# Eight row transfers of the second trunk, issued by GpSimd behind its block copies instead of by ScalarE

## The chip, the cores and the metric

The kernel runs on one core of a Trainium2 chip. The metric is the device time of one execution in microseconds (us), the median of the runs. TensorE is PE in the profile, VectorE is DVE, ScalarE is ACT, GpSimd is POOL and SyncE is SP. A `q` behind the name of an engine (ACTq, POOLq) marks what its sequencer issues, such as the start of a transfer.

## The reference, cut to what matters

One layer of an encoder is applied to two inputs of 512 tokens, the two trunks: RMSNorm, neighbourhood attention with 16 heads, RMSNorm, and a mixture of 16 experts that each choose 64 tokens of a trunk. Only the first line of this cut concerns the change.

```python
def rmsnorm(x, g):
    ms = jnp.mean(xf * xf, axis=-1, keepdims=True)     # a sum of squares per token
    return xf * lax.rsqrt(ms + EPS) * g

def trunk(x, ...):
    u = rmsnorm(h, norm_mix_g[i])
    mix = neighbourhood_attention(u, na_w_qkv[ia], na_rpb[ia], na_w_o[ia])
    h = h + mix
    u = rmsnorm(h, norm_ffn_g[i])
    h = h + expert_choice_ffn(u, router_w[i], moe_w_gate[i], moe_w_up[i], moe_w_down[i])
    return rmsnorm(h, final_norm_g)

y_prompt, y_sample = trunk(x_prompt, ...), trunk(x_sample, ...)
```

## The kernel before

The kernel first does the attention of trunk 0 (the first 210 us or so), then that of trunk 1, then the experts, which take the larger part of the time. Each engine has one program in one fixed order, written out by hand; semaphores join them. There is no scheduler.

The attention of a trunk is done in four groups of four heads: `first_group`, `second_group`, `third_group`, `last_group`, one function of each name on each engine. The weights come in pairs of 1 MB through four slots. ACT makes the high half of each pair (`next_high`, which ends in `high`, L913), DVE the rest (`rest_pair`, L1437), and PE multiplies with both. `project_v` on PE makes the values: its first call in the third group makes v0 in PSUM bank 0 and v1 in bank 1, its second call makes v2 again in bank 0 and v3 again in bank 1 (L2173 with the high half of the weights, L2180 with the rest). Before it opens a bank it waits until the job before in that bank has been copied out, and for v0 to v3 it is ACT that copies, by `copy_v` (L962).

In the first three groups the probabilities of a head are turned by blocks: DVE turns 32x32 blocks in place (`STREAM_TRANSPOSE`, L1525), and 16 copies of 32x256 elements for each head move the blocks to where they belong. `SCALAR_MOVES` splits them between ACT (`move_pt`, L950) and GpSimd (its own `move_pt`, L746). Its keys (g, p) are the group of heads and the pair of heads in it. PE's `values` (L2290) waits for both engines' copies. In groups 0 and 2 GpSimd also issues four transfers, `shift_v`, behind the copies of the first pair (L758 and L759).

The second trunk needs the sums of squares of its 512 rows of `x`. They are made during the attention of trunk 0, from eight pieces of 128 rows and 512 columns, 256 KB each. There is one buffer for them, `piece`. Piece n+1 may be loaded only when piece n has been squared (`piece_done`), and squared only when it has landed (`piece_in`). All of it was done by ACT: `next_piece(n)` squares piece n-1 (L988) and issues piece n (L992). The nine calls stand in ACT's programs of the first three groups. Piece 3 is issued before ACT's `move_pt` of pair (1, 1), and `next_piece(4)` and `next_piece(5)` stand one behind the other after it, in front of `split_ot(A, 1, 1)` (L968).

DVE adds the pieces up and GpSimd overwrites the buffer with ones (L778), both when the eight squares are done.

Of the kernel before, what the change touches and what calls it, by code (L numbers as in the profile page):

```python
# [21 lines left out]
ACT = mybir.ActivationFunctionType  # L22
AX = mybir.AxisListType

P = 128
D = 1024
T = 512
# [58 lines left out]
ROUTER_BANKS = (2, 6)  # L86
SPLIT_ORDER = [*range(KC // 2, KC), *range(KC // 2)]
PIECES = 2 * TILES
IDLE_BANK = 2
Q_PARTS = 4  # L90
K_PARTS = 2
# [98 lines left out]
def encoder_kernel(nc, x, x_t, g_mix, g_ffn_col, g_ffn, g_fin, w_qkv, bias, w_o, router_w, w_gate, w_up, w_down, identity, y):  # L190
# [5 lines left out]
    with ExitStack() as ctx:  # L196
        def sb(name, shape, dt=F32):
            return ctx.enter_context(nc.sbuf_tensor(name, shape, dt))

        def sem(name):  # L200
            return ctx.enter_context(nc.semaphore(name))
# [8 lines left out]
        gf_col = sb("gf_col", [P, KC])  # L210
        ssq = sb("ssq", [P, 28 + PIECES])
        var = sb("var", [P, 28])
# [8 lines left out]
        with ExitStack() as attended:  # L221
            piece = attended.enter_context(nc.sbuf_tensor("piece", [P, D // 2], F32))
# [134 lines left out]
        piece_in, piece_done = sem("piece_in"), sem("piece_done")  # L357
# [135 lines left out]
        def wait_copied(eng, b, g, job):  # L493

            bank, before = turn(b, g, job)
            eng.wait_ge(free[bank], before + 1)
# [11 lines left out]
        def head_count(b, g):  # L508
            return HEADS * b + GROUP * g
# [217 lines left out]
        def _(pool):  # L727
# [12 lines left out]
            def move_pt(A, g, p):  # L740

                at = pool_moves(A)
                for half in range(PAIRED):
                    pool.wait_ge(pt_dve, A + half + 1)
                    for n in range(SCALAR_MOVES[g, p][half], MOVES):
                        nc.gpsimd.tensor_copy(*block_of(n, half)).then_inc(pt_carried, 1)  # L746
                        at += 1
                        pool.wait_ge(pt_carried, at)

            def shift_v(b, g):  # L750

                of = g % SHARED
                if of:
                    pool.wait_ge(voff_in, 32 * (GROUPS * b + g))
                else:
                    wait_copied(pool, b, g, "v2")
                    wait_copied(pool, b, g, "v3")
                pool.dma_start(v_off_all[0:HD, of, :, :], v_all[HD:P, of, 0:TILES - 1, :]).then_inc(voff_in, 16)  # L758
                pool.dma_start(v_off_all[HD:P, of, :, :], v_all[0:HD, of, 1:TILES, :]).then_inc(voff_in, 16)  # L759

            def move_blocks(b):
                for g, p in SCALAR_MOVES:
                    move_pt(head_count(b, g) + PAIRED * p, g, p)
                    if g % SHARED == 0 and p == 0:
                        shift_v(b, g)
                        shift_v(b, g + 1)

            nc.gpsimd.memset(v[:, 0, 0:P], 0.0).then_inc(zeros_done, 1)
            nc.gpsimd.memset(ones_of[0], 1.0).then_inc(zeros_done, 1)
# [6 lines left out]
            move_blocks(0)  # L776
            pool.wait_ge(piece_done, PIECES)
            nc.gpsimd.memset(ones_of[1], 1.0).then_inc(zeros_done, 1)  # L778
# [130 lines left out]
        def _(act):  # L909
# [25 lines left out]
            def exponentials(A, hh):  # L935
                act.wait_ge(nmx_done, A + hh + 1)
                for i in range(TILES):
                    nc.scalar.activation(scores[hh % 2][:, i, :], scores[hh % 2][:, i, :], ACT.Exp, bias=nmx[:, hh % 2, i:i + 1],  # L938
                                         accum_out=psum_row[:, hh % 2, i:i + 1]).then_inc(exp_done, 1)
# [12 lines left out]
            def cast_qk(b, g, what, m):  # L952
                if what == "k" and m == 1:
                    act.wait_ge(free[K_BANK], jobs_before(b, g, K_BANK))
                else:
                    wait_copied(act, b, g - 1 if g else None, f"{what}{m}")
                nc.scalar.copy(qk_part(what, m, 0), unsplit(what, m)).then_inc(qk_cast, 1)
# [12 lines left out]
            def next_high(b, g, last_job, what, of):  # L970

                if last_job is not None:
                    wait_full(act, b, g, last_job)
                n = pair_number(b, what, of)
                high(n // SLOTS, n % SLOTS)
# [5 lines left out]
                    act.wait_ge(ssq_xa, 1)  # L981
                square(0, xh, i, arena[:, 0, :], ssq_xa)

            def next_piece(n):

                if n:
                    act.wait_ge(piece_in, 16 * n)
                    nc.scalar.activation(piece[:, :], piece[:, :], ACT.Square, accum_out=ssq[:, 27 + n:28 + n]).then_inc(piece_done, 1)  # L988
                if n < PIECES:
                    if n:  # L990
                        act.wait_ge(piece_done, n)
                    act.dma_start(piece[:, :], x[T + n // 2 * P:T + (n // 2 + 1) * P, n % 2 * (D // 2):(n % 2 + 1) * (D // 2)]).then_inc(piece_in, 16)  # L992

            def split_x(n):

# [46 lines left out]
            def k_made(b, g):  # L1042
                act.wait_ge(full[K_BANK], jobs_before(b, g, K_BANK))
# [7 lines left out]
            def first_group(b):  # L1051
                A = head_count(b, 0)
                exponentials(A, 0)
                exponentials(A, 1)
                if b == 0:
                    cast_qk(b, 0, "q", 1)
                k_made(b, 0)
                next_high(b, 0, None, "k", 1)
                cast_qk(b, 0, "k", 1)
                copy_v(b, 0, 0)  # L1060
                copy_v(b, 0, 1)
                group_values(b, 0)
                next_high(b, 0, "v3", "w", 0)
                next_high(b, 0, "v3", "q", 2)
                if b == 0:
                    next_piece(0)
                cast_qk(b, 1, "q", 0)
                split_ot(A, 0, 0)
                exponentials(A, 2)
                exponentials(A, 3)  # L1070
                cast_qk(b, 1, "k", 0)
                move_pt(A + PAIRED, 0, 1)
                if b == 0:
                    next_piece(1)
                next_high(b, 0, "q1", "k", 2)
                split_ot(A, 0, 1)

            def second_group(b):
                A = head_count(b, 1)
                exponentials(A, 0)  # L1080
                exponentials(A, 1)
                cast_qk(b, 1, "q", 1)
                cast_qk(b, 1, "k", 1)
                next_high(b, 1, None, "v", 2)
                move_pt(A, 1, 0)
                split_ot(A, 1, 0)
                next_high(b, 1, "w7", "v", 3)
                if b == 0:
                    next_piece(2)
                exponentials(A, 2)  # L1090
                exponentials(A, 3)
                if b == 0:
                    next_piece(3)
                move_pt(A + PAIRED, 1, 1)
                cast_qk(b, 2, "q", 0)
                cast_qk(b, 2, "k", 0)
                if b == 0:
                    next_piece(4)
                    next_piece(5)
                split_ot(A, 1, 1)  # L1100
                next_high(b, 1, "q1", "w", 1)

            def third_group(b):
                A = head_count(b, 2)
                exponentials(A, 0)
                exponentials(A, 1)
                cast_qk(b, 2, "q", 1)
                copy_v(b, 2, 0)
                k_made(b, 2)
                next_high(b, 2, None, "q", 3)  # L1110
                cast_qk(b, 2, "k", 1)
                copy_v(b, 2, 1)
                group_values(b, 2)
                next_high(b, 2, "v3", "k", 3)
                next_high(b, 2, "v3", "w", 2)
                if b == 0:
                    next_piece(6)
                    next_piece(7)
                next_high(b, 2, "w7", "w", 3)
                split_ot(A, 2, 0)  # L1120
                exponentials(A, 2)
                exponentials(A, 3)
                move_pt(A + PAIRED, 2, 1)
                cast_qk(b, 3, "q", 0)
                cast_qk(b, 3, "k", 0)
                if b == 0:
                    next_piece(8)
                split_ot(A, 2, 1)

            def last_group(b):  # L1130
# [302 lines left out]
        def _(dve):  # L1433
# [28 lines left out]
            def mean_square(c):  # L1462

                cols = slice(TILES * c, TILES * (c + 1) if c < 3 * TRUNKS else TILES * c + 1)
                if c < TRUNKS:
                    dve.wait_ge(piece_done, PIECES)
                    halves = ssq[:, 28:28 + PIECES].rearrange("p (i a) -> p i a", a=2)
                    nc.vector.tensor_reduce(ssq[:, cols], halves, AX.X, ALU.add).then_inc(ssq_xd, 1)
# [649 lines left out]
        def _(pe):  # L2118
# [403 lines left out]
            def idle_products(n):  # L2522
                for _ in range(n):
                    nc.tensor.matmul(bank(IDLE_BANK)[:, (TILES - 1) * P:TILES * P], v[:, 0, 0:P], v[:, 0, 0:P], start=True, stop=True)

# [254 lines left out]
```

## Time and profile before

| what | us |
|---|---|
| median of 3 runs (1513.92 to 1514.67) | 1514.42 |
| the profiled execution, its own time | 1513.21 |
| its span, first to last instruction | 1511.4 |
| PE busy | 1496.6 (99%) |
| DVE busy | 1335.3 (88%) |
| ACT busy | 1283.8 (85%) |
| POOL busy | 443.9 (29%) |

The times of all rows below are from the start of the span. What lies around the span is 1.8 us. A row of the timeline gives the start, the duration, the engine, the line and the operation; the bracket behind it gives how long the engine had been idle and who ended that. Matmuls overlap in these rows: they start every 0.227 us although each shows 0.39 us.

### The profile page before, as it was taken

To read this page: it belongs to the slowest core of one execution; us is meant where nothing else is said; L and a number is where in the kernel's file an instruction comes from. 1 tells how busy PE (TensorE), PEld (TensorE's weight loads), DVE (VectorE), ACT (ScalarE), POOL (GpSimd) and SP (SyncE) were. 2 spreads that over 40 slices of the span, in tenths; PEclk is the share of its full clock that TensorE was granted. 3 is DMA by queue.
4 is the path that set the end of the run, shared out by engine and by line. 5 is a ranking of instruction groups with operands and counts; after the bars stand their busy time and mean duration, and the time that the engine had idled before them with its cause. 6 is when DMAs were issued, how large, how long until landed. Compare 5 with 4: busy or idle time off the path is not lost.

```text
span 1511.4 us, 21957 instructions
## 1 busy us (share of the span) xinstructions
PE 1496.6 (99%) x7514; PEld 1212.0 (80%) x7514; DVE 1335.3 (88%) x1415; ACT 1283.8 (85%) x1611; POOL 443.9 (29%) x354
## 2 busy tenths in 40 slices
PE   9999999999999999999999999999999999999997
PEld 8888888878864888888888888888888888888876
DVE  7776887787864999999999999999999999999988
ACT  6777766676653799999999999999999999999997
POOL 0434203252222224232332423224232322520103
PEclk9999999999999999999999999999999999999999
DMA  9615447333575999999999999999999999999998
GB/s 351 210 71 179 150 166 267 98 126 126 188 260 217 399 420 393 416 401 398 410 403 410 394 407 401 396 412 397 409 392 396 413 397 407 397 410 382 391 394 345
DMA packets 156023, 498.57 MB, mean 330 GB/s; under 512 B 11008, under 2 KB 36736, under 8 KB 155968
## 3 DMA queue, kind: packets, MB, share of 16 engines
q1 hardware_dynamic: 144624, 461.54, 77.9%
q0 software_dynamic: 10048, 34.22, 7.4%
q10 hardware_dynamic: 1296, 2.10, 0.4%
q8 instruction: 32, 0.52, 0.1%
q14 instruction: 23, 0.19, 0.0%
HBM read 473.70 MB, written 20.97 MB: 327 GB/s over the span
## 4 chain that ended last, share of the span: by engine, by line
PE 82%; ACT 5%; DVE 5%; issue 3%; DMA 2%; POOL 2%; SPq 0%; POOLq 0%; ACTq 0%; DVEq 0%
PE ps L2124 71%; PE ps L2173 4%; PE ps L2180 2%; ACT w_high L1286 2%; POOL arena L746 2%; DVE w_rest L1437 1%; ACT arena L950 1%; PE ps L2442 1%; PE ps L2224 1%; DMA raw<-w_gate 1%; PE ps L2290 1%; DVE arena L1511 1%; ACT arena L1257 1%; DVE arena L1534 1%; DMA u_rows<-arena 1%
## 5 line engine op out<-in xcount | busy, mean ns | idle before, releaser
L1437 DVE TENSOR_TENSOR w_rest<-raw,w_high 128x2048 fp32r<-128x2048 f32 x212 | 479.9, 2294 | 36.9 <-ACT w_high L1286 25.1
L1286 ACT CAST w_high<-raw 128x2048 fp32r<-128x2048 f32 x184 | 352.1, 1915 | 17.6 <-PE ps L2124 14.7
L2124 PE MATMUL ps<-w_high,xt_high 128*128 128x512 f32 x984 | 305.2, 390 | 0.7 <-DVE w_rest L1437 0.6
L2124 PE MATMUL ps<-w_rest,xt_high 128*128 128x512 f32 x984 | 304.3, 389 | 0.0
L2124 PE MATMUL ps<-w_high,xt_rest 128*128 128x512 f32 x984 | 304.3, 389 | 0.0
L2124 PEld LDWEIGHTS ps<-w_high,xt_high 128*128 128x128 f32 x984 | 184.1, 188 | 41.6 <-DVE w_rest L1437 2.4
L1437 DVE TENSOR_TENSOR w_rest<-early,w_high 128x2048 fp32r<-128x2048 f32 x90 | 204.4, 2287 | 13.4 <-ACT w_high L1286 13.3
L2124 PEld LDWEIGHTS ps<-w_high,xt_rest 128*128 128x128 f32 x984 | 184.7, 188 | 38.5
L2124 PEld LDWEIGHTS ps<-w_rest,xt_high 128*128 128x128 f32 x984 | 184.7, 188 | 38.4
L1437 DVE TENSOR_TENSOR w_rest<-raw_more,w_high 128x2048 fp32r<-128x2048 f32 x92 | 206.0, 2275 | 4.7 <-ACT w_high L1286 4.7
L870 POOL DMA_INDIRECT h_rows<-xh,rows x15 | 109.2, 7280 | 303.8 <-ACT xh L1268 303.8
L1257 ACT COPY arena<-arena 32x256 f32<-32x256 f32 x464 | 187.3, 404 | 10.6
L1286 ACT CAST w_high<-early 128x2048 fp32r<-128x2048 f32 x90 | 172.3, 1915 | 10.9 <-PE ps L2124 8.9
L1286 ACT CAST w_high<-raw_more 128x2048 fp32r<-128x2048 f32 x92 | 175.8, 1912 | 2.9 <-PE ps L2124 1.9
L827 POOL DMA_INDIRECT xh<-u_rows,aff x60 | 137.4, 2291 | 78.1 <-DVE v L1941 50.0
L746 POOL COPY arena<-arena 32x256 f32<-32x256 f32 x184 | 103.4, 562 | 179.7 <-DVE arena L1525 169.4
L2124 PE MATMUL ps<-ut_high,w_high 128*128 128x512 f32 x240 | 95.5, 398 | 0.2 <-DVE w_rest L1586 0.2
L861 POOL TENSOR_TENSOR xh<-xh,grow 128x1024 f32<-128x1024 f32 x15 | 36.2, 2410 | 197.7 <-DVE w_rest L1437 192.1
L2124 PE MATMUL ps<-ut_rest,w_high 128*128 128x512 f32 x240 | 93.6, 390 | 0.0
L2124 PE MATMUL ps<-ut_high,w_rest 128*128 128x512 f32 x240 | 93.5, 390 | 0.0
L938 ACT ACTIVATE arena<-arena,nmx 128x256 f32<-128x256 f32 x128 | 63.4, 497 | 30.1 <-DVE nmx L1515 29.5
L950 ACT COPY arena<-arena 32x256 f32<-32x256 f32 x200 | 80.9, 404 | 9.3 <-DVE arena L1525 4.8
(323 smaller groups left out, 2471.3 us busy)
## 6 DMA issues: line engine op xcount, KB each, us to landing
raw<-w_down SPq DMA_DIRECT2D x64, 1024.0 KB, 9.1
raw<-w_gate SPq DMA_DIRECT2D x62, 1024.0 KB, 8.0
raw<-w_up SPq DMA_DIRECT2D x62, 1024.0 KB, 9.8
raw_more<-w_down SPq DMA_DIRECT2D x32, 1024.0 KB
early<-w_down SPq DMA_DIRECT2D x32, 1024.0 KB, 8.0
raw_more<-w_gate SPq DMA_DIRECT2D x31, 1024.0 KB
raw_more<-w_up SPq DMA_DIRECT2D x31, 1024.0 KB
early<-w_gate SPq DMA_DIRECT2D x31, 1024.0 KB, 9.9
```

The costliest lines, as they stand in the source:

```text
L746: nc.gpsimd.tensor_copy(*block_of(n, half)).then_inc(pt_carried, 1)
L827: pool.indirect_dma_start(xg[:, t * SPAN:(t + 1) * SPAN], None, u_pieces, at).then_inc(gathered, 16)
L861: nc.gpsimd.tensor_tensor(tokens, tokens, weights, ALU.mult).then_inc(rows_scaled, 1)
L870: pool.indirect_dma_start(h_dram, bass.IndirectOffsetOnAxis(ap=rows[:, e:e + 1], axis=0), ys, None, compute_op=ALU.add).then_inc(scattered ...
L938: nc.scalar.activation(scores[hh % 2][:, i, :], scores[hh % 2][:, i, :], ACT.Exp, bias=nmx[:, hh % 2, i:i + 1], accum_out=psum_row[:, hh % ...
L950: nc.scalar.copy(*block_of(n, half)).then_inc(pt_moved, 1)
L1257: nc.scalar.copy(to_chunks[columns, :, tokens], from_blocks[tokens, :, columns]).then_inc(turn_step[h], 1)
L1286: nc.scalar.copy(w_high[:, i % SLOTS, :], src).then_inc(high_done, 1)
L1437: nc.vector.tensor_tensor(w_rest[:, j, :], src, w_high[:, j, :].bitcast(F32), ALU.subtract).then_inc(rest_done, 1)
L2124: done = nc.tensor.matmul(out, lhs, rhs, start=start and part == 0, stop=stop and part == 2)
L2173: nc.tensor.matmul(out[i], tokens[:, at], w_high[:, j:j + SHARED, kc * GC:(kc + 1) * GC], start=kc == 0 and tokens is ut_high, stop=False)
L2180: last = nc.tensor.matmul(out[i], ut_high[:, at], w_rest[:, j:j + SHARED, kc * GC:(kc + 1) * GC], start=False, stop=kc == KC - 1)
```

## The change

GpSimd issues the eight transfers, by a new function `load_piece`. The table `PIECES_BEHIND` says behind the block copies of which pair of heads: piece 0 behind (0, 0), 1 behind (0, 1), 2 behind (1, 0), 3 to 5 behind (1, 1), 6 and 7 behind (2, 0). ACT only waits for each and squares it (`square_piece`), where `next_piece` stood.

```diff
+PIECES_BEHIND = {(0, 0): (0,), (0, 1): (1,), (1, 0): (2,), (1, 1): (3, 4, 5), (2, 0): (6, 7), (2, 1): ()}
@@ GpSimd
+            def load_piece(n):
+
+                if n:
+                    pool.wait_ge(piece_done, n)
+                pool.dma_start(piece[:, :], x[T + n // 2 * P:T + (n // 2 + 1) * P, n % 2 * (D // 2):(n % 2 + 1) * (D // 2)]).then_inc(piece_in, 16)
+
             def move_blocks(b):
                 for g, p in SCALAR_MOVES:
                     move_pt(head_count(b, g) + PAIRED * p, g, p)
                     if g % SHARED == 0 and p == 0:
                         shift_v(b, g)
                         shift_v(b, g + 1)
+                    if b == 0:
+                        for n in PIECES_BEHIND[g, p]:
+                            load_piece(n)
@@ ScalarE
-            def next_piece(n):
-
-                if n:
-                    act.wait_ge(piece_in, 16 * n)
-                    nc.scalar.activation(piece[:, :], piece[:, :], ACT.Square, accum_out=ssq[:, 27 + n:28 + n]).then_inc(piece_done, 1)
-                if n < PIECES:
-                    if n:
-                        act.wait_ge(piece_done, n)
-                    act.dma_start(piece[:, :], x[T + n // 2 * P:T + (n // 2 + 1) * P, n % 2 * (D // 2):(n % 2 + 1) * (D // 2)]).then_inc(piece_in, 16)
+            def square_piece(n):
+
+                act.wait_ge(piece_in, 16 * (n + 1))
+                nc.scalar.activation(piece[:, :], piece[:, :], ACT.Square, accum_out=ssq[:, 28 + n:29 + n]).then_inc(piece_done, 1)
@@ second_group
                 exponentials(A, 3)
                 if b == 0:
-                    next_piece(3)
+                    square_piece(2)
                 move_pt(A + PAIRED, 1, 1)
                 cast_qk(b, 2, "q", 0)
                 cast_qk(b, 2, "k", 0)
                 if b == 0:
-                    next_piece(4)
-                    next_piece(5)
+                    square_piece(3)
+                    square_piece(4)
                 split_ot(A, 1, 1)
```

Everywhere else `next_piece(n)` becomes `square_piece(n - 1)`, and `next_piece(0)` goes.

ACT, pair (1, 1) of the second group, before: from the last block copies (L950) over the two casts of `cast_qk` (L957), the squares and issues of pieces 3 and 4, to `split_ot` (L968) and the high half of the pair "w", 1 (L913).

```order
L950 COPY arena<-arena 32x256 x7
L957 CAST qk<-early 128x512 [waits free5]
L957 CAST qk<-early 128x512 [waits free0]
L988 ACTIVATE piece,ssq<-piece 128x512 [waits piece_in]
L992 DMA piece<-x 128x512 [waits piece_done]
L988 ACTIVATE piece,ssq<-piece 128x512 [waits piece_in]
L992 DMA piece<-x 128x512 [waits piece_done]
L968 CAST ot_high<-ps 128x512 [waits pv_mm]
L913 CAST w_high<-raw 128x2048 [waits raw_in3,full1]
```

The same place in the changed kernel, where the line numbers are ten higher:

```order
L960 COPY arena<-arena 32x256 x7
L967 CAST qk<-early 128x512 [waits free5]
L967 CAST qk<-early 128x512 [waits free0]
L997 ACTIVATE piece,ssq<-piece 128x512 [waits piece_in] x2
L978 CAST ot_high<-ps 128x512 [waits pv_mm]
L923 CAST w_high<-raw 128x2048 [waits raw_in3,full1]
```

The two squares stand where they stood; the two issues between and behind them are gone, and so is the issue of piece 3 ahead of the block copies.

GpSimd, pairs (1, 1) and (2, 0), before: the block copies (L746) of two pairs, then the transfers of `shift_v`.

```order
L746 COPY arena<-arena 32x256 [waits pt_carried] x7
L746 COPY arena<-arena 32x256 [waits pt_dve,pt_carried]
L746 COPY arena<-arena 32x256 [waits pt_carried] x7
L758 DMA v_off<-v 64x768 [waits free1,free0,pt_carried]
L759 DMA v_off<-v 64x768
L758 DMA v_off<-v 64x768 [waits voff_in]
L759 DMA v_off<-v 64x768
L746 COPY arena<-arena 32x256 [waits pt_dve]
```

The same place in the changed kernel, from the end of the copies of pair (1, 1) on:

```order
L747 COPY arena<-arena 32x256 [waits pt_carried] x7
L766 DMA piece<-x 128x512 [waits piece_done,pt_carried]
L766 DMA piece<-x 128x512 [waits piece_done] x2
L747 COPY arena<-arena 32x256 [waits pt_dve]
L747 COPY arena<-arena 32x256 [waits pt_carried] x7
L747 COPY arena<-arena 32x256 [waits pt_dve,pt_carried]
L747 COPY arena<-arena 32x256 [waits pt_carried] x7
L759 DMA v_off<-v 64x768 [waits free1,free0,pt_carried]
L760 DMA v_off<-v 64x768
L759 DMA v_off<-v 64x768 [waits voff_in]
L760 DMA v_off<-v 64x768
L766 DMA piece<-x 128x512 [waits piece_done] x2
```

Piece 3, which ACT issued ahead of its own copies of pair (1, 1), stands behind GpSimd's copies of that pair, with pieces 4 and 5 behind it; pieces 6 and 7 stand behind the four transfers of `shift_v`.

## Rows read from the trace of the kernel before

**Rows 1.** The page's busy time by engine: busy us, share of the span, instructions.

```profile
PE 1496.6 (99%) x7514; PEld 1212.0 (80%) x7514; DVE 1335.3 (88%) x1415; ACT 1283.8 (85%) x1611; POOL 443.9 (29%) x354
```

**Rows 2.** Waits of PE from 60 to 215 us: us in total, times, longest.

```profile
PE ps L2290 <- POOL arena L746: 0.6, 2, 0.4
PE ps L2224 <- DVE qk L1605: 0.3, 1, 0.3
```

**Rows 3.** The tile `piece`: its eight landings, from issue.

```profile
DMA to landing us min/median/max: 2.5/4.5/5.1
```

**Rows 4.** Timeline of ACT, second and third group, around the pieces.

```profile
104.76 0.51 ACT L938 ACTIVATE arena<-arena,nmx 128x256 f32<-128x256 f32 x1 [0.41 <-ACT piece L988]
...
109.83 6.84 ACT L950 COPY arena<-arena 32x256 f32<-32x256 f32 x16 [0.41 <-DVE arena L1525]
...
117.75 0.63 ACT L988 ACTIVATE piece<-piece 128x512 f32<-128x512 f32 x1
...
118.50 0.33 ACTq L992 DMA_DIRECT2D piece<-x  x1
123.32 0.63 ACT L988 ACTIVATE piece<-piece 128x512 f32<-128x512 f32 x1 [4.85 <-DMA piece<-x]
...
124.45 0.59 ACT L968 CAST ot_high<-ps 128x512 fp32r<-128x512 f32 x1 [0.41 <-ACT piece L988]
...
132.28 0.69 ACT L962 ACTIVATE v<-ps,rstd 128x512 f32<-128x512 f32 x1 [0.33 <-PE ps L2180]
...
135.18 0.69 ACT L962 ACTIVATE v<-ps,rstd 128x512 f32<-128x512 f32 x1
...
154.75 0.63 ACT L988 ACTIVATE piece<-piece 128x512 f32<-128x512 f32 x1 [4.87 <-DMA piece<-x]
...
155.94 1.90 ACT L913 CAST w_high<-raw 128x2048 fp32r<-128x2048 f32 x1 [0.46 <-PE ps L2124]
...
160.37 0.51 ACT L938 ACTIVATE arena<-arena,nmx 128x256 f32<-128x256 f32 x1 [2.04 <-DVE nmx L1515]
...
173.92 0.63 ACT L988 ACTIVATE piece<-piece 128x512 f32<-128x512 f32 x1
...
174.64 0.58 ACT L968 CAST ot_high<-ps 128x512 fp32r<-128x512 f32 x1
```

**Rows 5.** Timeline of POOL: block copies and the transfers behind them.

```profile
56.22 0.58 POOL L759 DMA_DIRECT2D v_off<-v  x1
60.16 0.52 POOL L758 DMA_DIRECT2D v_off<-v  x1 [3.37 <-DMA v_off<-v]
...
109.65 9.92 POOL L746 COPY arena<-arena 32x256 f32<-32x256 f32 x16 [9.61 <-DVE arena L1525]
...
146.25 0.52 POOL L758 DMA_DIRECT2D v_off<-v  x1 [0.56 <-POOL arena L746]
146.76 0.52 POOL L759 DMA_DIRECT2D v_off<-v  x1
150.02 0.52 POOL L758 DMA_DIRECT2D v_off<-v  x1 [2.75 <-DMA v_off<-v]
```

**Rows 6.** Timeline of PE around 134 us, where `project_v` opens bank 0 again.

```profile
133.90 0.39 PE L2173 MATMUL ps<-w_high,ut_high 128*128 128x512 f32 x1
```

**Rows 7.** Timeline of DVE: it splits pair "v", 2, then pair "v", 3.

```profile
113.35 2.50 DVE L1437 TENSOR_TENSOR w_rest<-raw,w_high 128x2048 fp32r<-128x2048 f32 x1
...
119.38 2.34 DVE L1437 TENSOR_TENSOR w_rest<-raw,w_high 128x2048 fp32r<-128x2048 f32 x1
```

**Rows 8.** The chain that ended last: a block copy of GpSimd.

```profile
113.76 2.35 POOL arena L746
```

**Rows 9.** Timeline of PE: its last products.

```profile
1496.02 7.05 PE L2724 MATMUL ps<-early,xh 128*128 128x512 f32 x24
```

**Rows 10.** Windows at the end; the figure behind POOL's is the granted clock.

```profile
1504.00:1506.00 2.00, 0.00 (x0) 0.00 (x0) 1.53 (x7) 1.02 (x4) 0.00 (x0) 0.91 1.03 422
1506.00:1508.00 2.00, 0.00 (x0) 0.00 (x0) 0.00 (x0) 0.02 (x1) 0.46 (x1) 0.50 0.12 47
```

More of the change, by code:

```diff
@@ L1064, in first_group @@
                 next_high(b, 0, "v3", "q", 2)
-                if b == 0:
-                    next_piece(0)
                 cast_qk(b, 1, "q", 0)
@@ L1073, in first_group @@
                 if b == 0:
-                    next_piece(1)
+                    square_piece(0)
                 next_high(b, 0, "q1", "k", 2)
@@ L1088, in second_group @@
                 if b == 0:
-                    next_piece(2)
+                    square_piece(1)
                 exponentials(A, 2)
@@ L1116, in third_group @@
                 if b == 0:
-                    next_piece(6)
-                    next_piece(7)
+                    square_piece(5)
+                    square_piece(6)
                 next_high(b, 2, "w7", "w", 3)
@@ L1126, in third_group @@
                 if b == 0:
-                    next_piece(8)
+                    square_piece(7)
                 split_ot(A, 2, 1)
```

## The prediction

> **What bounds the kernel now.** I read three views in this order. The page's busy times come first [rows 1]: PE is busy for 1496.6 of 1511.4 us, so an edit pays only where it shortens or lengthens a wait of PE. The waits of PE between 60 and 215 us, the stretch in which all eight pieces are loaded and squared, come second [rows 2]. There are three: two on GpSimd's block copies, 0.6 in total with 0.4 the longer (those of pair (1, 0), about 100 us, and those of pair (1, 1), about 119.6), and one of 0.3 on DVE's qk. All that ACT or GpSimd can give back there is 0.9 us, whatever they save. The third view is the timeline of ACT and GpSimd around the pieces, and it asks the other question: which of the moved steps now comes so late that PE must wait where it did not.
>
> **What the change takes away.** ACT no longer issues. Behind a square without an issue, the next instruction starts 0.72 us after the square's start (173.92 to 174.64); behind one with an issue it is 1.13 and 1.19 (123.32 to 124.45, 154.75 to 155.94) [rows 4]. That is 0.41 to 0.47 for each of the seven squares with an issue behind them, about 3 us of ACT's time; the issue itself shows 0.33 us (118.50), and the rest is the wait for ACT's own square. Most of it lies beside PE's work. Two of the seven lie ahead of a wait of PE: the one near 78 us, whose chain runs over DVE to the block copies that PE awaits about 100, and the one before 104.76, whose chain runs over the exponentials to those that PE awaits about 119.6. The gain is bounded by the two waits, 0 to 0.6 us. I take 0.4, since both chains pass DVE work that also waits for PE's products, which do not come earlier. By 119 us GpSimd's copies are then some 0.6 us earlier than before and PE 0.4, a difference of 0.2 that I use below.
>
> **What it moves, pieces 0 to 2.** Pieces 0 and 1 are asked for long before they are squared. Piece 2 is asked for when square 1 is done, as before, and a slower transfer by 0.5 to 1 us would delay ACT's block copies at 109.83 by as much at most. ACT ends them at 116.67, GpSimd its own at 119.57 [rows 4, 5], so this costs nothing; the cover is 2.9 us.
>
> **What it moves, pieces 3 and 4.** This is the place that decides. Before, ACT issued piece 3 ahead of the block copies of pair (1, 1), and it had landed when ACT came to square it at 117.75. Now GpSimd issues it behind its own copies of that pair, which end at 119.57 (109.65 + 9.92) [rows 5]. ACT is there at 117.75 and waits. In times of the trace of before:
>
> - From GpSimd's last copy to its next transfer instruction 0.56 us (146.25) [rows 5]: piece 3 is issued at 120.13.
> - From issue to square. On ACT's queue it was 4.82 (118.50 to 123.32) [rows 4], and the eight landings run from 2.5 to 5.1 [rows 3]. The nearest rows of GpSimd's own queue are `shift_v`'s of 192 KB: from the second issue until GpSimd goes on 3.94 (56.22 to 60.16) and 3.26 (146.76 to 150.02) [rows 5]. A piece has 256 KB and comes from DRAM like ACT's, and GpSimd's instruction takes 0.52 where ACT's takes 0.33, so I take ACT's row with 0.2 on top, 5.0. The bounds are 3.3 and 7. Square 3 starts at 125.13.
> - From that start to the issue of piece 4, 0.75 as in 117.75 to 118.50, and another 5.0: square 4 starts at 130.88.
> - ACT goes on 0.72 later, at 131.60, where it went on at 124.45 [rows 4]. ACT is 7.15 us late.
>
> Queued behind the waiting square are `split_ot`, the high half of "w", 1, eight exponentials, a cast and `copy_v` of v0 at 132.28. DVE does not catch up, for its next step needs `split_ot`, and ACT's exponentials need DVE's. ACT has 0.33 idle ahead of `copy_v` [rows 4]. PE opens bank 0 again for v2 at 133.90 [rows 6], and v0 is copied by 132.97: slack 0.93. PE therefore waits 7.15 - 0.33 - 0.93 = 5.9 us, less the 0.2 from above: 5.7. PE had work until then, so nothing of ACT's old wait of 4.85 was on the path, and nothing is given back for it. The copy of v1 ends at 135.87, 2.9 us after that of v0 [rows 4], and the products that need its bank start 16 x 0.227 = 3.6 us after those of v2, so there is no second wait.
>
> **TensorE's clock.** At the end of the program the last product ends at 1503.07 [rows 9]. The granted clock is 0.91 from 1504 to 1506 and 0.50 after that [rows 10], so it had fallen from 2.4 to 1.2 GHz by about 1505.6, 2.6 us after the last product. A wait of 5.7 us should let it fall, and the first products behind it then take twice as long. No row shows how soon it comes back. The bounds are no loss and 2.6 us; I take 1.3, the middle. By the Trainium skill (TensorE: Matmul & The Clock Gate, Part 1) the default state is the throttled one and activity releases it; the end of this trace agrees, with 0.50 after the last product.
>
> **What it moves, pieces 5 to 7.** Piece 5 is issued at about 131.7 and is not needed before 149. GpSimd's copies of (2, 0) are late with ACT, at most 1.3 us more than PE is, and then come the four transfers; they have cover until about 155.7, where `values` starts (133.90 plus 96 products of 0.227). Pieces 6 and 7 follow only behind them. Before, GpSimd was through with the four at 151.06 (150.02 plus two instructions of 0.52) [rows 5] and ACT had issued piece 6 some 4.85 before 154.75, at 149.9. So square 6, at 154.75 before, comes 1 to 2.7 us later, less 0.47, and ACT's high half at 155.94 with it by 0.8 to 2.2. ACT then idles 2.04 us at 160.37 [rows 4], which covers it. I put it at 0, bound 0.5. GpSimd's waits in front of the copies of (2, 1) end at about 157, and those begin at 165. Should the cover be gone, that delay goes to PE in full. SyncE's queue issues nothing else than before.
>
> **The sum.** -0.4 + 5.7 + 1.3 = +6.6 us on the profiled execution's 1513.21, that is 1519.8. That execution is 1.2 us under the median; on the median of 1514.42 it is 1521.0. Behind 215 us PE is busy almost without a break [rows 1], so what it loses it keeps.
>
> **A rule on GpSimd's transfers.** A copy by GpSimd takes 2.35 us from 113.76 [rows 8], where the sixteen at 109.65 take 0.62 on average, and it ends with DVE's splitting of pair "v", 2 (113.35 to 115.85). DVE splits pair "v", 3 from 119.38 to 121.72 [rows 7], just when piece 3 is to be issued. Against a blocked transfer stands the issue at 56.22, which fell into such DVE work and landed only 0.7 us later than the one at 146.76 [rows 5]. [...] By the row at 56.22 the sum would be 0.7 higher, which is inside the forecast.
>
> **Rivals.**
>
> 1. *Piece 3 is held until DVE is done.* The issue counts from 121.72 instead of 120.13, 1.6 us more, and one or two transfers on GpSimd's queue take 6 instead of 5. The sum is 6.6 + 1.6 + 1 to 2, about +9 to +10. For it: the stretched copies. Against it: the row at 56.22. Time 1524.
> 2. *The wait is nearly hidden.* Both transfers land in 2.5 to 3.3 us, the low bounds. ACT is then 2.2 to 3.8 late, PE waits 0.7 to 2.3, the clock stays up, and the sum is +0.3 to +1.9: no change that can be told. For it: the minimum of 2.5 in [rows 3] and GpSimd's 3.26. Against it: ACT's own two waits were 4.85 and 4.87, in this very place. Time 1515.5.
> 3. *Faster.* The seven gaps of 0.43 come off ACT and, with them, the path: -3.0, time 1511.4. It decides from the point at which GpSimd issues piece 3 by 112.7, so that it lands by 117.75; its copies hold it until 119.57. And PE has only 0.9 us of waits to give [rows 2]. This is also the case in which the table of positions works as meant, with ACT free and GpSimd early.
>
> **How the numbers follow.** Forecast (+3 to +8) 0.68; rival 1 0.18; rival 2 0.10; rival 3 0.04. A measurement of this kernel can tell about 0.2%, 3.0 us. The low end of the forecast is both transfers at 3.9 with the clock up: 6.6 - 2.2 - 1.3 = +3.1, just above the bound. So slower by over 0.2% gets 0.85, within 0.2% 0.11, and faster 0.04. The range reaches from +3.1 to rival 1 at +10: 1517.5 to 1524.5.
>
> **What the changed profile would show.** Right: a row of ACT's square waiting for `DMA piece<-x` three times or more instead of twice, the first of them from 117 to about 125; GpSimd's issue of piece 3 directly behind its copies, near 119.7; `copy_v` near 139; a wait of PE on `ACT v L962`'s counterpart of 5 to 6 us before a product of `project_v`, followed by a stretch with a granted clock under 1; the waits on GpSimd's copies before 120 us smaller than 0.6. The gap behind each square is 0.72. Wrong: no such wait of PE; or PE already waiting elsewhere; or a landing far from 5.0, by which the sum moves twice the difference. If trunk 1 or the experts took another time than before, an absorption would be at work that I have not seen.

## The result and the profile after

The changed kernel takes 1519.12 us (median of 7 runs; 1519.11 of the six that are used), the kernel before 1513.85 beside it (7 runs): 5.3 us more, ratio 1.0034 with a 95% interval of 1.0024 to 1.0043. One run of 1742.73 us, with a granted clock of 0.81, is not used. The profiled execution took 1519.12 with a span of 1517.3, against 1513.21 and 1511.4. In a second series the changed kernel had 1517.44 against 1513.39 (1.0026, 1.0015 to 1.0036). So the loss is 4 to 5 us.

The page's busy times, as in [rows 1]:

```profile
PE 1497.5 (99%) x7514; PEld 1211.9 (80%) x7514; DVE 1335.7 (88%) x1415; ACT 1286.1 (85%) x1611; POOL 448.5 (30%) x362
```

PE does the same 7514 products in 0.9 us more of busy time; the other 5 us of the span are waits. The waits of PE between 60 and 225 us, against [rows 2]:

```profile
PE ps L2176 <- ACT v L972: 3.4, 1, 3.4
PE ps L2293 <- POOL arena L747: 0.4, 1, 0.4
PE ps L2227 <- DVE qk L1608: 0.3, 1, 0.3
```

One wait is new: 3.4 us in `project_v` for ScalarE's `copy_v`. Of the two waits on GpSimd's block copies one is gone. Now ScalarE's timeline, against [rows 4]; the squares are at L997, `split_ot` at L978, `copy_v` at L972:

```profile
115.74 1.15 ACT L967 CAST qk<-early 128x512 fp32r<-128x512 f32 x2
...
122.44 0.64 ACT L997 ACTIVATE piece<-piece 128x512 f32<-128x512 f32 x1 [5.55 <-DMA piece<-x]
...
127.89 0.64 ACT L997 ACTIVATE piece<-piece 128x512 f32<-128x512 f32 x1 [4.72 <-DMA piece<-x]
...
128.52 0.57 ACT L978 CAST ot_high<-ps 128x512 fp32r<-128x512 f32 x1
...
131.44 0.51 ACT L948 ACTIVATE arena<-arena,nmx 128x256 f32<-128x256 f32 x1 [0.54 <-DVE nmx L1518]
...
135.90 0.69 ACT L972 ACTIVATE v<-ps,rstd 128x512 f32<-128x512 f32 x1
```

There are two waits in a row for a landing, 5.55 and 4.72 us, where there was one of 4.85. `split_ot` starts at 128.52 instead of 124.45 and `copy_v` at 135.90 instead of 132.28, with no idle time of its own ahead of it. The exponentials still wait 0.54 for DVE, as before: DVE came late with ScalarE. GpSimd's side, against [rows 5]:

```profile
108.64 9.97 POOL L747 COPY arena<-arena 32x256 f32<-32x256 f32 x16 [3.62 <-DVE arena L1528]
118.91 0.54 POOL L766 DMA_DIRECT2D piece<-x  x1 [0.30 <-POOL arena L747]
123.46 0.54 POOL L766 DMA_DIRECT2D piece<-x  x1 [4.01 <-ACT piece L997]
128.91 0.54 POOL L766 DMA_DIRECT2D piece<-x  x1 [4.91 <-ACT piece L997]
```

Piece 3 is issued 0.30 after the last block copy. From issue to square it is 3.53 us for piece 3 (118.91 to 122.44) and 4.43 for piece 4 (123.46 to 127.89). And PE, against [rows 6]:

```profile
129.43 3.79 PE L2183 MATMUL ps<-w_rest,ut_high 128*128 128x512 f32 x16
136.64 0.50 PE L2176 MATMUL ps<-w_high,ut_high 128*128 128x512 f32 x1 [3.42 <-ACT v L972]
136.98 0.40 PE L2176 MATMUL ps<-w_high,ut_rest 128*128 128x512 f32 x1
137.22 0.40 PE L2176 MATMUL ps<-w_high,ut_high 128*128 128x512 f32 x1
137.46 0.56 PE L2176 MATMUL ps<-w_high,ut_rest 128*128 128x512 f32 x1
137.82 0.63 PE L2176 MATMUL ps<-w_high,ut_high 128*128 128x512 f32 x1
138.25 0.63 PE L2176 MATMUL ps<-w_high,ut_rest 128*128 128x512 f32 x1
```

Before the wait the products are ahead of the kernel before (the sixteen of L2183 started at 130.27). Behind the wait they first start 0.24 us apart and then 0.43, nearly twice the usual 0.227. The windows of this stretch show the clock; the figure behind POOL's is the granted one:

```profile
136.00:138.00 2.00, 1.36 (x5) 1.12 (x6) 1.97 (x7) 2.00 (x3) 0.00 (x0) 0.88 0.83 195
138.00:140.00 2.00, 2.00 (x7) 1.52 (x6) 2.00 (x4) 1.89 (x4) 0.39 (x1) 0.50 1.02 417
140.00:142.00 2.00, 2.00 (x8) 1.62 (x7) 2.00 (x2) 1.90 (x5) 1.82 (x3) 0.77 0.76 306
142.00:144.00 2.00, 2.00 (x10) 1.65 (x9) 2.00 (x3) 1.88 (x6) 1.94 (x2) 1.00 0.00 0
```

At 0.50 the clock is at 1.2 GHz. The three shares under 1 add up to 2 x (0.12 + 0.50 + 0.23) = 1.7 us lost.

What the whole place costs is read from the same products in both traces, the kernel before first in each pair:

```profile
75.06 0.39 PE L2124 MATMUL ps<-ut_high,w_rest 128*128 128x512 f32 x1
74.89 0.39 PE L2127 MATMUL ps<-ut_high,w_rest 128*128 128x512 f32 x1
141.15 3.79 PE L2180 MATMUL ps<-w_rest,ut_high 128*128 128x512 f32 x16
145.66 3.79 PE L2183 MATMUL ps<-w_rest,ut_high 128*128 128x512 f32 x16
```

Near 75 us, ahead of the first square, the changed kernel is 0.17 ahead, which is a difference between the two executions. At the first sixteen products of L2183 it is 0.84 ahead (129.43 against 130.27), so 0.67 was gained. Behind the wait, at 145.66, it is 4.51 behind. From 75 us on the change therefore costs 4.51 + 0.17 = 4.7 us: -0.7 of gain, 3.6 by the wait (the first product of v2 comes at 136.64 instead of 133.90 - 0.84 = 133.06), and the remaining 1.8 by the clock.

One more wait stands in this profile, 1.2 us for a transfer of `w_down`, near 1501 us:

```profile
PE ps L2727 <- DMA early<-w_down: 1.2, 1, 1.2
```

It stands in none of the ten other profiles taken with this change or a variant of this place, the second one of the changed kernel among them, so I do not count it as the change's. The 5.9 us between the two spans hold it. Why the median of this series lies 0.6 us above those 4.7 is not shown; what the clock may have to do with it follows below.

### The profile page after: what moved, and what is told of

It reads as the page before. It is cut to its first block, busy times and chain, and to the rows that moved or that the text cites. A ratio compares the mean times of both kernels' runs of the same rounds, so it can differ in the third digit from the quotient of the medians.

```text
span 1517.3 us, 21957 instructions
## 1 busy us (share of the span) xinstructions
PE 1497.5 (99%) x7514; PEld 1211.9 (80%) x7514; DVE 1335.7 (88%) x1415; ACT 1286.1 (85%) x1611; POOL 448.5 (30%) x362
## 4 chain that ended last, share of the span: by engine, by line
PE 82%; DVE 5%; ACT 4%; DMA 3%; issue 3%; POOL 2%; SPq 0%; POOLq 0%; DVEq 0%; ACTq 0%
PE ps L2127 71%; PE ps L2176 3%; PE ps L2445 2%; DVE w_rest L1440 2%; POOL arena L747 2%; PE ps L2183 2%; ACT w_high L1289 1%; DMA early<-w_down 1%; PE ps L2227 1%; PE ps L2293 1%; ACT arena L960 1%; DMA raw<-w_up 1%; ACT arena L1260 1%; DVE arena L1514 1%; DVE arena L1537 1%
## 5 line engine op out<-in xcount | busy, mean ns | idle before, releaser
L837 POOL DMA_INDIRECT xh<-u_rows,aff x60 | 137.5, 2291 | 78.2 <-DVE v L1944 50.1
```

Of the source, the lines that this page charges most:

```text
L837: pool.indirect_dma_start(xg[:, t * SPAN:(t + 1) * SPAN], None, u_pieces, at).then_inc(gathered, 16)
```

## The experiments

All times are medians with the kernel before beside them on the same chip. "Over" is the difference of the two medians.

| run | us | before | over | ratio, 95% interval |
|---|---|---|---|---|
| changed kernel | 1519.12 | 1513.85 | +5.3 | 1.0034 (1.0024 to 1.0043) |
| changed kernel, again | 1517.44 | 1513.39 | +4.1 | 1.0026 (1.0015 to 1.0036) |
| ScalarE issues, piece 3 late | 1517.12 | 1513.18 | +3.9 | 1.0025 (1.0016 to 1.0035) |
| piece 3 behind pair (1, 0) | 1516.17 | 1513.18 | +3.0 | 1.0024 (1.0015 to 1.0033) |
| the same, DVE's pair v, 3 later | 1514.45 | 1513.55 | +0.9 | 1.0008 (0.9999 to 1.0017) |
| products in the wait | 1516.44 | 1513.18 | +3.3 | 1.0021 (1.0012 to 1.0030) |
| products in the wait, again | 1516.31 | 1513.39 | +2.9 | 1.0020 (1.0011 to 1.0029) |
| ScalarE asks for 3 and 4 | 1513.01 | 1513.55 | -0.5 | 0.9995 (0.9986 to 1.0004) |
| squares later | 1512.44 | 1513.18 | -0.7 | 0.9996 (0.9987 to 1.0006) |
| squares later, again | 1513.03 | 1513.55 | -0.5 | 1.0000 (0.9991 to 1.0009) |
| ScalarE issues, squares later | 1513.57 | 1513.55 | 0.0 | 1.0000 (0.9991 to 1.0009) |

**Theory.** The place of piece 3's issue costs, not the engine that issues: it stands behind GpSimd's block copies of pair (1, 1), so ScalarE waits for two landings in a row, `copy_v` is late, PE waits and its clock drops. **Rivals.** GpSimd's queue costs wherever it issues; the six other pieces cost too; the clock's dip is made up later.

### ScalarE issues, but late

The kernel before with only the issue of piece 3 moved behind ScalarE's block copies of pair (1, 1).

```diff
-                if n < PIECES:
+                if n < PIECES and n != 3:
@@ second_group, behind move_pt(A + PAIRED, 1, 1) and the two casts
                 if b == 0:
+                    ask_piece(3)
                     next_piece(4)
                     next_piece(5)
```

> The kernel before, ScalarE issues all pieces, but piece 3 is issued behind ScalarE's block copies of pair (1, 1) and the two casts instead of ahead of them. Theory (the place, not the engine): piece 3 is issued near 117.8 us, lands 4.8 later, square 4 starts near 128, ScalarE is 4.9 us late at split_ot, TensorE waits 3.4 to 3.7 us before the first product of v2, the clock falls to its lower level near it, and the time is 3.5 to 6 us over the kernel before. Rival (GpSimd's queue is the cause): no wait of TensorE there and a time within 1 us of the kernel before.

The time is 3.9 us over, as the theory has it, without GpSimd issuing anything. How it comes about is only partly as expected. ScalarE issues at 116.55 and waits 4.55 and 5.39:

```profile
116.55 0.34 ACTq L996 DMA_DIRECT2D piece<-x  x1
122.15 0.63 ACT L988 ACTIVATE piece<-piece 128x512 f32<-128x512 f32 x1 [4.55 <-DMA piece<-x]
...
128.26 0.63 ACT L988 ACTIVATE piece<-piece 128x512 f32<-128x512 f32 x1 [5.39 <-DMA piece<-x]
```

But PE's wait stands in two places, 2.28 us on GpSimd's block copies at 121.87 and 1.34 on `copy_v` at 137.53, as its timeline shows:

```profile
121.87 0.66 PE L2295 MATMUL ps<-arena,v_off 128*64 128x128 f32 x8 [2.28 <-POOL arena L746]
...
137.53 0.50 PE L2178 MATMUL ps<-w_high,ut_high 128*128 128x512 f32 x1 [1.34 <-ACT v L962]
```

The clock did not fall in this profile, though that was expected. The first of the waits was new to me: GpSimd's sixteen copies took 12.03 us from 109.70 instead of 9.92. The next run shows the same. It does not change what this run says of piece 3, because the second wait sets the time whatever the first was: `split_ot` is 4.9 us late (129.39 against 124.45), and v2's first product starts at 137.53 instead of 133.90, 3.6 us late, when `copy_v` is done. The first wait only took its part of the same 3.6.

### Piece 3 earlier on GpSimd

```diff
-PIECES_BEHIND = {(0, 0): (0,), (0, 1): (1,), (1, 0): (2,), (1, 1): (3, 4, 5), (2, 0): (6, 7), (2, 1): ()}
+PIECES_BEHIND = {(0, 0): (0,), (0, 1): (1,), (1, 0): (2, 3), (1, 1): (4, 5), (2, 0): (6, 7), (2, 1): ()}
```

> The changed kernel with piece 3 issued by GpSimd behind its block copies of pair (1, 0) instead of (1, 1); nothing else moved. Theory (the place of piece 3 is the cause): piece 3 has landed when ScalarE comes to it, square 4 starts at 123 to 124.5 us instead of 127.9, TensorE does not wait for copy_v before the products near 133, the clock stays at its full level, and the time is within 2 us of the kernel before (1512 to 1516 us). GpSimd's own copies of (1, 1) start about 0.7 us later, since it waits for square 2 first, and TensorE's wait for them near 119 may be up to 0.9 us. Rival (transfers from GpSimd's queue are slower or disturb it, wherever they stand): square 4 still late by 3 us or more and the time at 1517 or more.

The wait for `copy_v` is gone, as the theory said, but square 4 starts at 126.00, not by 124.5, the clock falls, and the time is 3.0 us over the kernel before, not within 2. GpSimd's copies took 11.83 us instead of 9.97:

```profile
108.73 0.54 POOL L766 DMA_DIRECT2D piece<-x  x1 [4.12 <-ACT piece L997]
109.31 11.83 POOL L747 COPY arena<-arena 32x256 f32<-32x256 f32 x16
121.43 0.54 POOL L766 DMA_DIRECT2D piece<-x  x1 [0.30 <-POOL arena L747]
```

The chain that ended last names the copy that took so long, the fifteenth of sixteen:

```profile
118.33 2.34 POOL arena L747
```

And DVE's timeline has its splitting of pair "v", 3 from 118.08 to 120.41 in this run:

```profile
118.08 2.33 DVE L1440 TENSOR_TENSOR w_rest<-raw,w_high 128x2048 fp32r<-128x2048 f32 x1
```

A block copy that takes 0.4 us alone came 0.25 us after DVE had begun, and ended 0.26 us after DVE was done. PE waited 2.58 us for it at 121.28, and the clock was at 0.50 for 3.4 us behind that (0.83 on average from 120 to 130). In the kernel before, the last of the sixteen copies starts 0.2 us ahead of the same DVE operation (119.17 against 119.38), takes 0.40 us and is not held; in the changed one the copies end at 118.61 and the operation starts at 118.41, which is the same spacing. That spacing is no margin, for one copy starts 0.20 us ahead of the operation in this run too (117.88) and in the run before it (118.93). What differs is how many copies are left behind that one: none in the kernel before and in the changed one, one with ScalarE issuing late, two here. With ScalarE issuing late, DVE's operation came 0.25 us earlier (119.13 against 119.38) and GpSimd's copies began 0.05 later (109.70 against 109.65). So a shift of 0.3 us between the two was enough to leave a copy behind and cost PE about 2. The theory on piece 3 held; I had not seen this danger.

### The same with DVE's operation out of the way

```diff
@@ VectorE, second_group
                 copy_q(b, g, 1)
-                rest_pair(b, "v", 3)
+                if b:
+                    rest_pair(b, "v", 3)
@@ third_group
                 biased(A, b, g, 1)
+                if b == 0:
+                    rest_pair(b, "v", 3)
                 rest_pair(b, "w", 1)
```

> The run with piece 3 behind pair (1, 0), and on VectorE, for trunk 0 alone, the splitting of pair v, 3 moved from behind copy_q to behind the biased scores of the third group. Theory (that run lost its time to one block copy of GpSimd that VectorE's splitting held for 2.3 us, and to the clock behind it): GpSimd's 16 copies of pair (1, 1) take 9.5 to 10 us instead of 11.8, TensorE's wait before 121 us is 0.7 or less instead of 2.6, square 4 starts near 123.5, no wait for copy_v, the clock stays up, and the time is within 1 us of the kernel before. Rival (the start of the copies 0.7 us later, or the issue itself, is what cost): the copies still end near 121 and the time stays 2 us or more over the kernel before.

```profile
109.72 0.61 POOL L766 DMA_DIRECT2D piece<-x  x1 [4.04 <-ACT piece L997]
110.37 10.07 POOL L747 COPY arena<-arena 32x256 f32<-32x256 f32 x16
120.73 0.54 POOL L766 DMA_DIRECT2D piece<-x  x1 [0.30 <-POOL arena L747]
```

The copies took 10.07 us again, the clock stayed up until the end of the program, and 2.1 of the 3.0 us came back, as far as two series can be set against each other. PE's wait at 120.58 was 0.86, over the 0.7 expected, and what is left of the loss, 0.9, sits there: the copies begin 1.67 us after the start of square 2 (108.70 to 110.37), while it is 0.63 in the run below in which ScalarE issues piece 3 (108.39 to 109.02). So an issue on GpSimd between a square and the copies delays them by 1.0: 0.6 is its own length (109.72 to 110.37), the rest the wait for the square's end.

### Products in the wait

Fourteen added products of 512 columns between the two calls of `project_v`, into a bank that nobody reads then. They keep PE busy while it would wait.

```diff
@@ TensorE, third_group
                 project_v(b, g, 0, v)
+                if b == 0:
+                    pe.wait_ge(ot_done, 2 * (GROUPS * b + g))
+                    for _ in range(14):
+                        nc.tensor.matmul(bank(4), ut_high[:, 0:P], ut_high[:, 0:T], start=True, stop=True)
                 project_v(b, g, 2, v)
```

> The changed kernel with 14 added products on TensorE, 512 columns each, into a PSUM bank that nobody reads then, between the two calls of project_v in the third group of trunk 0; they take some 3.2 us of the wait for copy_v and are additional work. Theory (1.7 us of the loss is the lower clock behind the wait): the granted clock stays at its full level from 130 to 145 us, the products of v2 start at the same time as in the changed kernel (136.6) or up to 0.4 later, and the time is 1.3 to 1.9 us under the changed kernel's. Rival (the wait alone costs, the clock's dip is made up later): the time is that of the changed kernel within 0.5 us.

```profile
133.95 3.33 PE L2345 MATMUL ps<-ut_high 128*128 128x512 f32 x14
```

The windows from 134 to 140 us of that run:

```profile
134.00:136.00 2.00, 2.00 (x11) 1.65 (x10) 1.96 (x5) 2.00 (x8) 0.00 (x0) 1.00 0.00 0
136.00:138.00 2.00, 2.00 (x10) 1.69 (x9) 1.97 (x8) 2.00 (x2) 0.00 (x0) 1.00 0.81 240
138.00:140.00 2.00, 2.00 (x10) 1.65 (x9) 2.00 (x4) 1.90 (x5) 0.40 (x2) 1.00 1.01 414
```

The clock stays at 1.00, and the kernel with fourteen products more is 2.0 us nearer to the kernel before than the changed one was (expected was 1.3 to 1.9). The added products do not only fill the wait: `copy_v` of v0 ends at 136.53, and v2's first product starts at 137.13, behind the last added one, 0.6 us later than it could. So the 2.0 is the clock less that overrun. It was across two series, so both were run once more on one chip.

> The changed kernel again, to stand beside the one with the products in the wait on one chip. Expected 4.5 to 5.5 us over the kernel before; its profile shows again one wait of TensorE for copy_v of 3 to 4 us and a stretch of 3.4 us with the clock at its lower level right behind it. Open is whether TensorE's wait of 1.2 us for the last transfer of the program, seen once in its first profile, belongs to the change: if so it is there again, if not it is gone.

> The products in the wait once more. Expected: 1.3 to 2.2 us under the changed kernel beside it, with the granted clock at its full level until the end.

The changed kernel was +4.1 us this time, the one with the products +2.9: 1.1 us between them, less than the 1.3 to 2.2 expected. The runs of the changed kernel spread from 1516.42 to 1520.35, those with the products from 1515.13 to 1517.66. The changed kernel was expected at 4.5 to 5.5 us over. Its profile is its slowest run, 1520.35, and lies outside what was expected too: piece 4 came 5.36 us after its issue (124.11 to 129.48), PE waits 4.4 us instead of 3 to 4, and the lower clock lasts 6.8 us instead of 3.4:

```profile
136.00:138.00 2.00, 0.00 (x0) 0.00 (x0) 1.96 (x6) 2.00 (x7) 0.00 (x0) 0.50 0.06 16
138.00:140.00 2.00, 1.79 (x4) 1.49 (x5) 1.97 (x8) 2.00 (x3) 0.00 (x0) 0.50 0.94 295
140.00:142.00 2.00, 2.00 (x6) 1.53 (x5) 2.00 (x2) 1.86 (x4) 0.76 (x2) 0.50 1.01 408
142.00:144.00 2.00, 2.00 (x8) 1.59 (x8) 2.00 (x2) 1.90 (x5) 1.88 (x3) 0.82 0.49 198
```

Behind PE's new start at 138.21 the clock is at 0.50 until about 142.7, which costs 2.3 us. The wait of 1.2 us near 1500 us is not there.

How much the clock takes differs from run to run, and the mean granted clock that each run has on record fits the two series together. Of the eight runs here three have a mean of 0.999 and take 1516.42 to 1516.45; the five with 0.997 or 0.998 take 1517.24 to 1520.35. In the first series all six have 0.996 to 0.998 and take 1518.37 to 1520.49. Only two of these runs have a profile, so it is not shown that the clock stayed up behind the wait in the three at 0.999. If it did, the changed kernel without the lower clock is 3.0 us over the kernel before (1516.44 against 1513.39), and the lower clock adds the rest: 1.8 and 2.3 us in the two profiles.

### Only pieces 3 and 4 back on ScalarE

```diff
-PIECES_BEHIND = {(0, 0): (0,), (0, 1): (1,), (1, 0): (2,), (1, 1): (3, 4, 5), (2, 0): (6, 7), (2, 1): ()}
+PIECES_BEHIND = {(0, 0): (0,), (0, 1): (1,), (1, 0): (2,), (1, 1): (5,), (2, 0): (6, 7), (2, 1): ()}
@@ ScalarE, second_group
                     square_piece(2)
+                    ask_piece(3)
@@
                     square_piece(3)
+                    ask_piece(4)
                     square_piece(4)
```

ScalarE's two transfers count on a semaphore of their own, `g_in`, on which squares 3 and 4 then wait; these lines are left out above.

> The changed kernel, but pieces 3 and 4 are issued by ScalarE as in the kernel before; the other six by GpSimd as in the changed kernel. Theory (only pieces 3 and 4 cost, the other six give the 0.4 us ahead of 100 to 120 us): square 3 does not wait, square 4 starts near 122.5 to 123, TensorE has no wait for copy_v, and the time is 0 to 1 us under the kernel before. Rival (the six others cost as well, by the queue or by the later pieces 6 and 7): the time is 1 us or more over the kernel before.

1513.01 against 1513.55: the loss is gone, with six of the eight transfers on GpSimd. Square 4 starts at 122.86 and there is no wait for `copy_v`. The six others cost nothing that these runs can tell.

### The squares moved instead

Square 3 behind the high half of "w", 1, square 4 behind the copy of v1, square 6 behind `split_ot` of pair (2, 0); the table of the changed kernel stays.

```diff
@@ ScalarE, second_group
-                if b == 0:
-                    square_piece(3)
-                    square_piece(4)
                 split_ot(A, 1, 1)
                 next_high(b, 1, "q1", "w", 1)
+                if b == 0:
+                    square_piece(3)
@@ third_group
                 copy_v(b, 2, 1)
+                if b == 0:
+                    square_piece(4)
@@
                     square_piece(5)
-                    square_piece(6)
                 next_high(b, 2, "w7", "w", 3)
                 split_ot(A, 2, 0)
+                if b == 0:
+                    square_piece(6)
```

> The changed kernel with three squares moved on ScalarE: square 3 behind the high half of pair w, 1; square 4 behind the copy of v1; square 6 behind split_ot of pair (2, 0). GpSimd issues as in the changed kernel. Theory: no square waits more than 0.5 us, TensorE does not wait for copy_v, the gain of 0.4 us ahead of 120 us stays, and the time is 0 to 1 us under the kernel before. Rival (GpSimd's waits for the squares hold up its block copies of pair (2, 0) or (2, 1), or the third group needs the 5 us elsewhere): TensorE waits at values of (2, 0) or later, and the time is 1 us or more over the kernel before.

> The run with the squares later once more, beside the three others on one chip. Expected: 0.3 to 1.2 us under the kernel before, and no slower than any of the other three.

PE's waits from 60 to 225 us in the first of these two runs:

```profile
PE ps L2295 <- POOL arena L747: 0.3, 1, 0.3
PE ps L2229 <- DVE qk L1610: 0.3, 1, 0.3
```

The late issue of piece 3 is harmless as soon as nobody stands at the square. The medians are 0.7 and 0.5 us under the kernel before; the intervals hold 1, so this is no gain that these runs can tell. The second run was expected to be no slower than the others beside it; with 1513.03 it is level with the 1513.01 above. In the same places, but with ScalarE issuing:

> The kernel before, ScalarE issues all pieces, with the squares of pieces 3, 4 and 6 (each with the issue of the next piece behind it) moved to the places of the run with the squares later. Theory (what that run gained comes from the issues ahead of 120 us that ScalarE no longer makes, not from the moved squares): within 0.5 us of the kernel before. Rival (the 5 us waits taken off ScalarE gained it): 0.5 to 1.5 us under the kernel before, as with GpSimd's issues. A risk as with the late issue by ScalarE: VectorE's splitting of pair v, 3 starts a few tenths earlier against GpSimd's last block copy and holds it for 2.3 us.

That is 1513.57 against 1513.55, with PE's two waits of 0.6 on the block copies as in [rows 2]. ScalarE's old waits of 4.85 and 4.87 were worth nothing, and what small gain there is comes with the issues that ScalarE no longer makes.

## Why the prediction was right or wrong, step by step

Forecast was +6.6 us (1521.0), measured +5.3 (1519.12), inside the range and on the side forecast. The second series, +4.1, is inside the range as a difference, and with 1517.44 just under its low end of 1517.5. The path was right; one term of the sum was mis-sized by 2 us. By its steps:

- **The gain ahead of 120 us, 0.4.** It measured 0.67, more than the bound of 0.6 that the two waits gave: 0.84 ahead at the sixteen products of L2183, less the 0.17 that stood there at 75 us. As forecast, one of the two waits on block copies is gone, but the other is still 0.37 instead of 0.41, so part of the gain shows in no row of waits. Behind most squares the next instruction now starts 0.63 us after the square's start (127.89 to 128.52), not 0.72.
- **The place that decides.** Right: two landings in a row, `split_ot` and DVE late with them, one wait for `copy_v` at v2, none at v3. The run with ScalarE issuing late and the run with pieces 3 and 4 back on ScalarE show it from both sides.
- **Its size: mis-sized.** The step "from issue to square, 5.0" measured 3.53 and 4.43, so the two landings took 7.96 us instead of 10.0. The 0.56 from the last copy to the issue was 0.30, and the 0.75 from square 3 to the issue of piece 4 was 1.02 (122.44 to 123.46), which cancel. GpSimd's copies ended at 118.61 instead of 119.57; without the 0.17 between the executions that is 0.8 earlier, where 0.6 was forecast. `split_ot` was 4.07 us late by the clock, 4.2 with the 0.17, where the forecast had about 6.5, and PE waited 3.42 us, not 5.7. This is the largest miss, and the only one above 1 us. The prediction took ScalarE's row of 4.82 with 0.2 on top, where the nearest rows of GpSimd's own queue were 3.94 and 3.26. With 7.96 for 10.0 its own sum gives +4.6; the profile has 4.7.
- **TensorE's clock, 1.3.** It measured 1.7 to 1.8 here and 2.3 in the slowest run, 0.50 for 3.4 and 6.8 us. In the first profile it fell at about 137.5, after PE had started again at 136.64; in the slowest run, with 4.4 us of wait, it was down before PE started again at 138.21. The 1.3 was the middle between two bounds and not derived. The prediction tied the fall to a wait of 5.7 us and had the clock up at its low end, with both transfers at 3.9; they took 4.0 on average, and the clock fell all the same behind 3.4 us of wait. The comparisons with the added products give 2.0 and 1.1, both less the overrun of those products.
- **Pieces 5 to 7, 0.** Right. Square 6 waits 4.92 us, and ScalarE still idles 2.12 ahead of the exponentials at 164.88.
- **Rival 1, the transfer held by DVE, fell.** Piece 3 was issued at 118.91, 0.5 us into DVE's operation (118.41 to 120.75), took 0.54 like the others and landed sooner than piece 4. The second profile has the same, issued 0.50 into the operation and squared 3.70 later. What is held is a block copy, not a transfer: 2.34 us instead of 0.40 for the one that starts 0.25 us behind the operation in the run with piece 3 earlier, while the one that starts 0.20 ahead of it takes 0.40. By the Trainium skill (SBUF — State Buffer, section Who interferes with whom) an instruction of VectorE with two inputs in SBUF contends with one of GpSimd that reads SBUF, while a `tensor_tensor` did not stall a transfer. The trace agrees with both, by these numbers.
- **What the prediction did not have.** It named ScalarE's lateness as the only danger of the place. The second one, some 2 us by one block copy if GpSimd's copies come 0.3 us later against DVE's operation, showed only in two of the experiments.
- **What was luck.** The measured +5.3 is nearer to 6.6 than the 4.7 that the change costs by the products' starts. The profiled execution, whose time is the median of its series, holds 1.2 us of waiting for `w_down` that no step of the prediction has.

## What to carry to other kernels

When a transfer is moved to another engine's queue, look up what that engine has to finish first, and compare that moment with the one at which the data is wanted: here 119.6 against 117.75, and with one buffer the lateness was passed on to the next piece. Moving the consumer, which costs nothing where it stands in idle time, repaired the loss as well as moving the issue back. And ScalarE's 3 us of saved issue time were worth 0.7 by the starts of the products, and 0.5 to 0.7 by medians that can't be told from nothing, since TensorE had only 0.6 us of waits on that path: read the waits of the engine that bounds before counting savings elsewhere.

## What the runs showed of the hardware that was not expected

- A transfer of 256 KB from GpSimd's queue took no longer in the median than one from ScalarE's. In the changed kernel the eight landings have a median of 3.7 us after issue (3.0 to 6.1, and 2.8 to 6.6 in its second profile), in the kernel before 4.5 (2.5 to 5.1). They are issued at other moments, so this does not compare the queues alone.
- A block copy of 0.4 us that meets DVE's 2.3 us operation on 128x2048 elements takes 2.34 us and ends 0.26 us behind it, while a transfer issued by GpSimd 0.5 us into the same operation is not held (issue 0.54 us, squared 3.53 us after it).
- After waits of PE of 2.6 and 3.4 us the clock fell only when PE was already working again (at 122.4 for a start at 121.28, and at 137.5 for one at 136.64); with a wait of 4.4 us it fell within the wait, near 136.0; and it did not fall after two waits of 2.3 and 1.3 us that lay 16 us apart. Two executions of one kernel had it for 3.4 and 6.8 us.
